# A two-layer diffusion backbone: the second adaLN row is copied ahead of rounding the first mixer unit, and the first norm's reciprocal, scalings and amplitudes stand ahead of that unit's low half

**Profiler page.** How to read it: one execution, slowest core, us unless ns; L and a number is a source line. 1 busy time by engine, 2 the same in 40 slices (tenths; PEclk the granted TensorE clock), 3 DMA queues, 4 the chain that set the end, 5 groups by cost and what they waited for, 6 DMA issues and landing times.

```text
span 1763.2 us, 21106 instructions
## 1 busy us (share of the span) xinstructions
PE 1605.9 (91%) x8071; PEld 1248.8 (71%) x8071; DVE 1170.8 (66%) x1247; ACT 922.4 (52%) x859; POOL 88.2 (5%) x126
## 2 busy tenths in 40 slices
PE   5799959899999999687779999999999999999994
PEld 3555536788788887564668856578888888888883
DVE  1635455754646566546478955568989888898985
ACT  2425742521222123549357744466777777777773
POOL 4001100010010010010020000000000000000000
PEclk9799979899999999888879999999999999999997
DMA  9365655686345554331079955589999999999996
GB/s 337 117 202 185 195 177 149 182 273 207 120 143 191 191 179 155 92 105 38 1 274 401 356 207 200 202 299 406 409 382 383 382 378 386 367 402 362 393 355 243
DMA packets 223699, 441.97 MB, mean 251 GB/s; under 512 B 10664, under 2 KB 133488, under 8 KB 223632
## 3 DMA queue, kind: packets, MB, share of 16 engines
q1 hardware_dynamic: 218592, 426.71, 67.5%
q0 software_dynamic: 4992, 14.32, 2.9%
q10 hardware_dynamic: 48, 0.01, 0.0%
HBM read 412.76 MB, written 28.25 MB: 250 GB/s over the span
## 4 chain that ended last, share of the span: by engine, by line
PE 52%; issue 34%; ACT 5%; DVE 5%; DMA 2%; SPq 2%; POOL 0%; POOLq 0%; ACTq 0%; DVEq 0%
PE bank L1600 32%; PE bank L1839 4%; PE bank L1907 3%; PE bank L1913 2%; PE bank L1630 2%; PE bank L1951 2%; PE bank L1855 2%; PE bank L1590 1%; PE bank L1944 1%; PE bank L1613 1%; SPq L502 1%; SPq L508 1%; DVE rstd L1096 1%; ACT w_hi L670 1%; PE bank L1695 1%
## 5 line engine op out<-in xcount | busy, mean ns | idle before, releaser
L670 ACT ACTIVATE w_hi<-raw 128x2048 fp32r<-128x2048 f32 (+1 forms) x340 | 617.0, 1829 | 347.2 <-PE bank L1839 78.9
L1425 DVE TENSOR_TENSOR w_lo<-raw,w_hi 128x2048 fp32r<-128x2048 f32 (+2 forms) x282 | 604.4, 2167 | 117.9 <-ACT w_hi L670 117.8
L1600 PE MATMUL bank<-h_hi,w_hi 128*128 128x512 f32 (+1 forms) x736 | 288.0, 391 | 55.8 <-DVE h_lo L1113 37.3
L1600 PE MATMUL bank<-h_hi,w_lo 128*128 128x512 f32 (+1 forms) x736 | 277.9, 378 | 0.0
L1600 PE MATMUL bank<-h_lo,w_hi 128*128 128x512 f32 (+1 forms) x736 | 276.8, 376 | 0.0
L1040 DVE TENSOR_TENSOR w_lo<-raw,w_hi 128x2048 fp32r<-128x2048 f32 (+1 forms) x58 | 130.2, 2251 | 140.9 <-ACT w_hi L670 140.9
L1600 PEld LDWEIGHTS bank<-h_hi,w_hi 128*128 128x128 f32 x736 | 144.3, 196 | 93.1 <-issue 46.0
L1839 PE MATMUL bank<-w_hi,xe_hi 128*128 128x512 f32 (+1 forms) x672 | 200.0, 379 | 7.4 <-DVE xe_lo L1448 7.4
L1839 PE MATMUL bank<-w_hi,xe_lo 128*128 128x512 f32 (+1 forms) x672 | 196.3, 373 | 0.0
L1839 PE MATMUL bank<-w_lo,xe_hi 128*128 128x512 f32 (+1 forms) x672 | 196.2, 373 | 0.0
L1600 PEld LDWEIGHTS bank<-h_lo,w_hi 128*128 128x128 f32 x736 | 144.0, 196 | 27.2 <-issue 3.1
(11 more groups left out here) (267 smaller groups left out, 1835.2 us busy)
## 6 DMA issues: line engine op xcount, KB each, us to landing
raw<-in_moe_w SPq DMA_DIRECT2D x227, 1024.0 KB, 8.1
raw<-in_moe_w SPq DMA_DIRECT2D x56, 768.0 KB, 5.8
raw<-in_w_mod SPq DMA_DIRECT2D x40, 1024.0 KB, 6.1
raw<-in_ffn_w SPq DMA_DIRECT2D x30, 1024.0 KB, 5.3
raw<-in_w_in SPq DMA_DIRECT2D x16, 1024.0 KB, 6.8
x_by_slot<-zeros SPq DMA_DIRECT2D x18, 512.0 KB, 7.8
y_by_slot<-zeros SPq DMA_DIRECT2D x18, 512.0 KB, 7.9
first_mod<-in_w_mod SPq DMA_DIRECT2D x8, 1024.0 KB, 20.1
```

Of the source, the lines that this page charges most:

```text
L670: return nc.scalar.activation(dst, src, ACT.Copy, scale=scale)
L1425: inc(V.tensor_tensor(wl[s][:, 0:n], raw[i % NR][:, 0:n], wh[s][:, 0:n].bitcast(F32), ALU.subtract), "e_lo")
L1600: last = mm(dst, l_[:, w_], r_[:, k, sel], start=(n == 0), stop=(n == 3 * k_n - 1))
```

**Old kernel.**

- time, median of 3 runs: 1763.9 us (1762.84 to 1764.82)
- the profiled execution's own time: 1765.08 us
- its span in the trace: 1763.2 us
- TensorE matmul (PE) busy: 1605.9 us, 91% of the span
- VectorE (DVE) busy: 1170.8 us, 66%
- ScalarE (ACT) busy: 922.4 us, 52%
- mean granted TensorE clock: 0.955 of full speed
- 0 to 34 us: PE busy, DMA share: 20.74 us, 0.97
- 34 to 54.13 us: PE busy, DMA share: 5.69 us, 0.76

**Computes.**

```python
m_x = jax.nn.silu(c) @ w_mod[l] + b_mod[l]              # adaLN vectors: shift, scale, gate, ...
m_c = jax.nn.silu(c_ctx) @ w_mod[l] + b_mod[l]
h_x = modulate(rmsnorm(x, norm1_g[l]), sh1x, sc1x)      # rmsnorm(x) * g * (1 + scale) + shift
h_c = modulate(rmsnorm(xc, norm1_g[l]), sh1c, sc1c)
o_c, o_x = mixer(h_c, h_x, ...)                         # u = h @ w_in, RG-LRU and conformer halves, @ w_out
x = x + g1x * o_x
...                                                     # norm 2, SwiGLU (layer 0), top-2-of-8 MoE (layer 1)
```

**Change tried.** ACT: `hi(KD)`, the rounding of the first mixer unit, leaves the pass of unit 6 and stands in the pass of unit 7 (u == KD - 1), behind `row_out(1)`. DVE: `lo(KD)`, the low half of the same unit, leaves the pass of unit 6 and stands inside the first norm, behind the reciprocal, the first two scalings and the amplitudes (which include `mods(0, 0)`). No instruction is added or removed.

```diff
@@ scalar engine @@
             for u, (kind, a, i) in enumerate(UNITS):
-                if u + 2 < NU:
+                if u + 2 < NU and u + 2 != KD:
                     hi(u + 2)
...
                 if kind == "ad" and a == 0 and i % 4 == 3:
                     row_out(i // 4)
+                if u == KD - 1:
+                    hi(KD)
                 for l, c_ in lru_at(u, 1):
                     decays(l, c_)
@@ vector engine, norm(l, which) @@
                     scaled(0)
                     scaled(1)
                     amplitudes(l, which)
+                    lo(KD)
                 else:
                     amplitudes(l, which)
                     inverse_root(l, which, 0)
```

**Outcome.** The kernel needs nearly the same time, 0.42% less.

The changed kernel took 1757.24 us (median of 6 runs, 1755.97 to 1760.26), the kernel before in the same comparison 1765.23 us (1762.84 to 1766.53). The ratio is 0.9958, 95% interval 0.9946 to 0.9971: faster by 0.42%, or 5 to 9.5 us.

The account below looks back on a forecast made before the run. TensorE's first mixer matmul was held to wait for a chain behind a late load; moving load-independent work into DVE's idle time gains 54.13 - 47.9 = 6.2 us, so 1763.9 - 6.2 = 1757.7 us, range 1754.5 to 1761.2.

Parts of the forecast that it names:

- a row of operations behind a late load: Before the first mixer matmul: rounding, low half, reciprocal (3.27 us), two scalings (1.29), amplitudes, first h tile delay TensorE to 54.13.
- DVE's idle time: Before the first unit's low half: 9.68 us in which reciprocal and two scalings can run, from 34.5 to about 39.1.
- 6.2 us at the first mixer matmul: TensorE's first mixer matmul starts at about 47.9 us instead of 54.13; nearly all of this gain expected at the end.
- the scaling and the low half of h: DVE's work left behind the first unit's low half: one scaling (0.65 us) and first h tile's low half (estimated 0.7).
- later loads move along: After the first mixer unit: later loads are released by consumption and shift too, keeping nearly all of the 6.2 us.
- The rival named there: Shifted stages granted 2% less clock over some 490 us of TensorE work: costs 10 us, about 1768; chance of slower 0.03.
- a loss at a later wait for data: After the first unit: part of the gain is lost at a later data wait, giving 1760 to 1761 us.
- The 48 matmuls of the first unit: TensorE's first mixer unit: they begin at the low clock, run back to back and still take 13.68 us.
- The amplitudes: On DVE ahead of the low half: done by 42.8 us, after row copy at about 40.7 and transposes about 1.0 later.
- the two h tiles: ACT makes the first two h tiles beside DVE's low half of the first mixer unit, 44.14 to 46.43 us.

**Why the prediction was right.**

**The cause of the gain.** The prediction said that the first mixer matmul waits for a row of operations behind a late load, that most of them don't need the load, and that they fit into DVE's idle time ahead of it. That is what the traces show. Before, the weights of the first mixer unit landed at 42.1 us, and behind them stood in one row: ACT's rounding (1.92 us), and on DVE the unit's low half (2.29), the reciprocal (3.27), two scalings (1.29) and the amplitudes (about 0.45), then ACT's first h tile (1.74 with its rounding) and its low half (0.70). The last part of that chain, in the kernel before:

```profile
51.03 0.18 DVE mod_t L1090 x2
...
51.23 0.26 DVE norm_scale L1106 x2
...
51.51 1.10 ACT h L738 x2
...
52.63 0.64 ACT h_hi L670
...
53.29 0.70 DVE h_lo L1113
```

Only the rounding and the low half of the unit need the load. DVE had stood idle for 9.68 us ahead of the low half. With the change, reciprocal, scalings and amplitudes are done at 41.2 us, ACT makes the first h tile beside DVE's low half, and TensorE starts at 47.38 instead of 54.13 us. The ratio is 0.9958 (0.9946 to 0.9971), 1757.24 against 1765.23 us.

**The size.** Forecast were 6.2 us at the first mixer matmul and nearly all of them at the end. The traces show 6.75 at the first matmul, 6.50 at the second unit and 6.59 at 1158 us. Of each, 0.34 isn't the change's: the load landed at 41.77 instead of 42.11 us in that execution, and over six profiled kernels it landed between 41.75 and 42.45. Counted from the start of ACT's rounding, TensorE's first mixer matmul came 54.13 - 42.13 = 12.00 us later before and 47.38 - 41.79 = 5.59 with the change, 6.41 us less. The 0.2 above the forecast are the scaling and the low half of h, 0.60 and 0.62 us in the chain where 0.65 and 0.7 had been put, and 0.07 us by which the unit's low half ended sooner behind the start of the rounding. Without the 0.34 the lead is 6.16 us at the second unit and 6.25 at 1158 us, as forecast.

The medians lie 8.0 us apart, but the kernel before has a median of 1764.24 us over 18 runs, 1 us less than over the first 6, which makes 7.0; and of the 7.7 us between the two spans 0.8 is one gather DMA at the end that took 5.37 instead of 6.18 us. The interval of the ratio (5 to 9.5 us) holds all of these. That the median of 1757.24 us lies within 0.5 us of the forecast 1757.7 is in part luck: the forecast started from 1763.9 us, the median of 3 runs, and the kernel before had 1765.23 in the comparison.

**Which part did it.** The prediction took the two parts together. With ACT's part alone, the row copied at 39.92 us and DVE's order as before, the kernel took 1763.72 us, ratio 0.9998 (0.9989 to 1.0007): DVE reached the last step of the amplitudes at 51.57 us, as against 51.23 before, with the load 0.34 us later. With DVE's part alone it took 1759.68 us, ratio 0.9969 (0.9958 to 0.9979): TensorE started at 49.39 us, because ACT copied the row at 43.83, behind the rounding, and DVE waited 6.75 us for it. Counted again from the start of ACT's rounding, the first mixer matmul came 12.00 us later before, 12.00 with ACT's part, 7.38 with DVE's part and 5.59 with both. So DVE's order is the main cause, 4.62 of the 6.41 us, and ACT's is worth the other 1.79, but only once DVE's is in place. By the Trainium skill (Perfetto Trace Analysis, Tensor Engine Instruction) ACT and DVE are strict FIFO; the trace with DVE's part alone agrees: the row's last product began at 38.66 us and took 1.07, and its copy of 0.36 us waited in ACT's queue until 43.83, behind a rounding whose data were not there.

**That it was idle time.** One more reciprocal of 3.35 us on DVE, ahead of the first, left TensorE's start at 47.41 us and the time at 1756.9 us (ratio 0.9952, 0.9938 to 0.9966). Counted from the start of the rounding, the first mixer matmul came after 5.58 us, in the changed kernel after 5.59. Before the change an operation of this size stood on the path. The third scaling, put ahead of the low half as well, moved the start by another 0.63 us to 46.75: this scaling, 0.60 us in the chain, had been on the path at its full length.

**No absorption later.** The prediction held that later loads move along, as each is released by the use of a buffer. The next load after the first unit's was not moved by the change: DVE's low half, which it follows, stayed where it was, and this load was issued at 46.46 us before and 46.05 after. Those behind it were: 68.85 became 62.36 us, 72.58 became 66.09, 86.51 became 80.03 and 112.79 became 106.22, each 6.5 to 6.6 us sooner. The stretch from the first mixer matmul to the last gather took 1694.17 us before and 1694.02 after, at a granted clock of 0.96 in both. The rival named there, a clock lower by 2% for some 490 us of TensorE's work, did not come, and neither did a loss at a later wait for data.

**One term was taken as fixed and is not.** The 48 matmuls of the first unit were to keep their 13.68 us; they took 13.94, and 0.26 us of the lead went there. They begin at the 1.2 GHz level (granted clock 0.50, 0.43 us from start to start) and go over to the 2.4 GHz level (0.23 us) 5.25 us after the first in the kernel before and 5.60 us in the changed one. That is the smaller part of the 0.26: the 14th matmul, at the high level in both, started 5.49 and 5.60 us after the first. From it to the 48th it took 7.78 us before and 7.93 after, 0.229 and 0.233 us from start to start; what made this difference is open.

**Two smaller steps missed, off the path.** The amplitudes were forecast by 42.8 us and were done at 41.2, as the row was copied at 39.59 instead of about 40.7 and its transposes took 0.61 us instead of about 1.0. Of the two h tiles that ACT was to make beside the unit's low half, the second was rounded at 46.99 us, behind the end of the low half at 46.02.

**What to carry to other kernels.**

Where a load lands late and starts a chain over several engines, list for every operation of the chain whether it needs the load; those that don't belong ahead of the first wait on it in each engine's queue, and the idle time before that wait (here 9.68 us on DVE) is the room for them. Go through all engines that feed the same point: here one queue's order was worth nothing alone and 1.8 us more at the start once the other was mended. Whether such a gain reaches the end can be read from two stretches of equal work in the traces before and after: here, where the loads from the second unit on are released by the use of buffers, it did nearly whole.

**What the runs showed of the hardware that was not expected.**

TensorE had been nearly idle before the first mixer unit (1.02 us of matmuls in the 13.47 us before it in the kernel before, 0.62 in 7.86 in the changed one), and its 48 equal matmuls began at 1.2 GHz in all six profiled kernels. When the first of them at the 2.4 GHz level came varied: 4.23 us after the first matmul with ACT's part alone (start 54.47 us), 4.38 with DVE's part alone (49.39), 5.25 before (54.13), 5.60 after (47.38), 6.02 with the added reciprocal (47.41), and 6.40 with the third scaling moved (46.75). The 48 took 13.12, 13.28, 13.68, 13.94, 13.99 and 14.14 us, in the same order. So this unit alone differs by up to 1.0 us between executions, more than the smallest step tried here (0.63 us). In the timeline of the changed kernel the start-to-start time goes from 0.43 us at the low level over 0.35 to 0.23 at the high one:

```profile
52.20 0.63 PE L1603 MATMUL bank<-h_hi,w_lo 128*128 128x512 f32 x1
52.63 0.51 PE L1603 MATMUL bank<-h_hi,w_hi 128*128 128x512 f32 x1
52.98 0.40 PE L1603 MATMUL bank<-h_lo,w_hi 128*128 128x512 f32 x1
53.21 0.40 PE L1603 MATMUL bank<-h_hi,w_lo 128*128 128x512 f32 x1
```

The Trainium skill (TensorE: Matmul & The Clock Gate, Part 1) tells that the point of the transition varies by about 500 ns either way from run to run, and, further on in the same part, that one kernel showed 6, 11 or 14 matmuls at the low level. These six spread over 2.2 us, more than the first figure; 10 to 15 matmuls came before the first at the high level, a spread like that of the second. The changed kernel and the one with the added reciprocal started within 0.03 us of each other and still differ by 0.42 us, so the start alone doesn't set the transition; whether it has a share in it, one profiled execution of each kernel can't tell.
